# A decoder layer on eight cores: other places, waits and sums for the late modulation halves

## The chip, the cores and the metric

The kernel runs on the 8 cores of one Trainium2 chip. Each core computes 64 of the 512 positions and needs nothing from another core. The metric is device time in microseconds, that of the slowest core. A core has TensorE (matrix products), VectorE, ScalarE and GpSimd for the rest, and SyncE, which here only issues transfers. Each engine works through its own instructions in order; a DMA (a transfer between memory and the core's on-chip buffers) is issued by one of them, in its order, and runs on 16 DMA engines that they share. Engines wait for each other by semaphores.

## The reference

One decoder layer in float32 with 1024 features, 16 heads of 64, and a feed-forward width of 2816. A vector `c` gives six modulation rows of 1024 numbers: shift, scale and gate for the mixing part (`sh_m`, `sc_m`, `gt_m`) and for the feed-forward part (`sh_f`, `sc_f`, `gt_f`). Cut to what matters:

```
mod = silu(c) @ w_ada + b_ada                    # w_ada 1024 x 6144
sh_m, sc_m, gt_m, sh_f, sc_f, gt_f = split(mod, 6)
h = rmsnorm(x, g_mix) * (1 + sc_m) + sh_m
proj = h @ w_in                                  # 1024 x 2840: queries, keys, values of two head groups
o_a = moba_attention(...)                        # 8 heads, blocks of keys
o_b = nsa_attention(...)                         # 8 heads, compressed, selected and window branch
x = x + gt_m * (concat(o_a, o_b) @ w_out)
h = rmsnorm(x, g_ffn) * (1 + sc_f) + sh_f
gate, up = split(h @ w_gu, 2)                    # 1024 x 5632
x = x + gt_f * ((silu(gate) * up) @ w_down)      # 2816 x 1024
```

The keys and values of the compressed branch are windows of 32 positions, flattened, with a position embedding added, through two dense layers (`compress`). Softmax logits have a bias that depends on the distance of query and key.

## The kernel before

**Stages.** Each core reads all weights once. Phase 1 (TensorE from about 20 to 73 us) projects all 512 positions to the compressed branch's inputs and to half the keys, while the first two modulation rows are computed; phase 2 gives the other keys and values and the core's own queries; phase 3 (to about 140 us) the remaining values. In phases 1 to 3 every block of weight rows `w` (24 of them, 8 a phase) is split by ScalarE (`w_high`) and VectorE (`w_low`) into a high and a low part, and TensorE makes three products of it (`tokens`). Between phase 3's products stand the four products of the compression's first layer (`hidden`). Then follow the attention (to about 180 us), the output projection (`project`), and the feed-forward part: 24 blocks of gate/up weights and 11 of down weights.

**Late halves.** Four of the six modulation rows are needed late. Their weights are read in 32 pieces called halves (`ada_l[h]`, 128 x 1024, 8 to a row). VectorE adds each, times one number per partition, to `acc_l` (`late(h)`, line 736, counted in `s_lc`); after eight, TensorE sums over the partitions (`reduce_late`, line 1139) and VectorE stores the row (`mod_late`, line 754). The rows come in the order `V_GTM`, `V_SCF`, `V_SHF`, `V_GTF`. Halves 0 to 7 have places of their own: four in `ring_a`, two in `VA`, two in `biasb`. From half 8 on all go through the four places of `ring_a`, and their load waits until the half before in the same place is added.

**The order of the loads.** SyncE's queue is written out in lines 357 to 412. Its loads are `mainw(j)` (1 MB: first modulation rows, queries, compression `w1`, output projection `wo`), `keyval(w)` (the weight rows of phases 1 to 3), `late(h)`, `offset(v)` (the bias row that `acc_l` starts with) and `ffn(f)`. A load whose place is not free holds back all behind it. GpSimd issues the first nine feed-forward blocks (line 453), each ring of buffers behind one wait; it also moves the phase 1 keys and values into `Kst` and adds the position embedding, which gives `R` (lines 435 to 447). The feed-forward blocks use 18 places: `ringz`, `ringc`, `ringm`, `ringn`, the four of `main`, the two of `ring_a`. `ringc` lies over the bytes of `xs`, `kcE`, `Kst` and `R`, whose lives end earlier. `biasb` is filled with the second head group's bias by ScalarE (`bias_fill(1)`, line 604).

## Time and profile before

| | us |
|---|---|
| median of 2 runs (270.03 to 270.06) | 270.04 |
| the profiled execution | 268.98 |
| its span, slowest core (core 6) | 266.9 |
| spans of the eight cores | 263.6 to 266.9 |
| TensorE busy | 226.3 (85%) |
| VectorE busy | 122.9 (46%) |
| ScalarE busy | 87.9 (33%) |

The core read 83.64 MB in its span, 315 GB/s. The page's slices (40 of 6.7 us) show the DMA engines at 9 tenths or more from 7 us to the end but for three slices between 113 and 133 us, and the lowest rates there, 275 and 246 GB/s.

How to read it: a share of busy time is an average over stages with different limits. TensorE's ends are modelled, so a busy TensorE is not TensorE at its peak. The time of an execution is 2 us more than its span, for what lies around the first and the last instruction.

### The profile page before, as it was taken

The numbers are of one execution on the slowest core, as the hardware profiler recorded it, in microseconds if no ns is written. First come the engines' busy times: TensorE is split into PE (matmuls) and PEld (weight loads), VectorE is DVE, ScalarE is ACT, GpSimd is POOL, SyncE is SP. The second block draws the span as 40 slices with busy tenths as digits, with TensorE's granted clock in tenths as the row PEclk, the third lists the DMA queues.
The fourth block names the chain that finished last, engine by engine and source line by source line (L and its number), as shares of the span: only waits on it lengthen the run. The fifth ranks groups of instructions, "written<-read, shape, count | busy, mean of one in ns | idle before, by whom it ended". The sixth has DMA issues, their size and how long they took to land.

```text
span 266.9 us, 3327 instructions; the slowest of 8 cores (263.6 to 266.9 us)
## 1 busy us (share of the span) xinstructions
PE 226.3 (85%) x1280; PEld 133.6 (50%) x1280; DVE 122.9 (46%) x223; ACT 87.9 (33%) x174; POOL 21.1 (8%) x34
## 2 busy tenths in 40 slices
PE   0477999999999999999999886993999999666673
PEld 0155677668754687666785643431233334233342
DVE  0546387778437949448757879506501010100002
ACT  2813223323732186566337546242200000000000
POOL 5003000000409001000004020000000000000000
PEclk9997799999999999999999999997799999999999
DMA  6999999999999999998799999999999999999991
GB/s 166 303 336 340 322 339 329 336 325 321 330 276 381 321 344 324 335 298 275 246 308 314 342 345 346 342 346 347 341 351 315 315 335 345 328 359 339 357 332 45
DMA packets 18511, 84.72 MB, mean 317 GB/s; under 512 B 2443, under 2 KB 3116, under 8 KB 12608
## 3 DMA queue, kind: packets, MB, share of 16 engines
q1 hardware_dynamic: 15864, 72.76, 82.1%
q0 software_dynamic: 1808, 10.83, 12.1%
q10 hardware_dynamic: 824, 0.92, 1.1%
q8 instruction: 10, 0.16, 0.3%
q14 instruction: 5, 0.04, 0.1%
HBM read 83.64 MB, written 0.33 MB: 315 GB/s over the span
## 4 chain that ended last, share of the span: by engine, by line
DMA 54%; PE 28%; DVE 7%; SPq 5%; issue 2%; ACT 2%; DVEq 0%; ACTq 0%
DMA ring_a<-ada_l_dram 15%; DMA main<-dn_dram 12%; DMA ringc<-gu_dram 10%; DMA main<-wq_dram 9%; PE ps L1035 9%; DMA VA<-ada_l_dram 7%; PE ps L1300 5%; PE ps L1177 3%; PE ps L1230 3%; SPq L346 2%; DVE acc_l L750 2%; PE ps L1134 1%; PE ps L1320 1%; PE ps L1107 1%; PE ps L1116 1%
## 5 line engine op out<-in xcount | busy, mean ns | idle before, releaser
L1035 PE MATMUL ps<-whi,hhi 128*128 128x512 f32 x96 | 40.5, 421 | 1.2 <-ACT VB L587 1.2
L1035 PE MATMUL ps<-whi,hlo 128*128 128x512 f32 x96 | 38.1, 397 | 0.0
L1035 PE MATMUL ps<-wlo,hhi 128*128 128x512 f32 x96 | 38.0, 396 | 0.0
L750 DVE SCALAR_TENSOR_TENSOR acc_l<-ring_a,silc,acc_l 128x1024 f32<-128x1024 f32 x24 | 30.7, 1280 | 3.2 <-DMA ring_a<-ada_l_dram 2.6
L485 ACT ACTIVATE whi<-wraw 128x512 fp32r<-128x512 f32 (+1 forms) x20 | 14.2, 712 | 31.4 <-PE ps L1035 18.9
L732 DVE TENSOR_TENSOR wlo<-wraw,whi 128x512 fp32r<-128x512 f32 (+1 forms) x20 | 16.7, 833 | 17.1 <-ACT whi L485 17.1
L1035 PEld LDWEIGHTS ps<-whi,hhi 128*128 128x128 f32 x96 | 18.3, 191 | 12.0 <-issue 6.1
L1035 PEld LDWEIGHTS ps<-whi,hlo 128*128 128x128 f32 x96 | 18.3, 191 | 4.3
L1035 PEld LDWEIGHTS ps<-wlo,hhi 128*128 128x128 f32 x96 | 18.4, 191 | 3.2
L974 DVE TENSOR_TENSOR actn<-ps,sil 128x512 f32<-128x512 f32 (+1 forms) x3 | 1.9, 647 | 38.2 <-ACT sil L678 38.2
L981 DVE TENSOR_TENSOR h<-ps,mod 128x256 f32<-128x256 f32 x2 | 0.8, 421 | 30.9 <-PE ps L1320 30.9
L1300 PE MATMUL ps<-ringz,xof 128*64 128x512 f32 (+1 forms) x64 | 14.3, 600 | 0.7 <-ACT xof L671 0.7
L630 ACT ACTIVATE PT<-ps 128x512 f32<-128x512 f32 x12 | 7.1, 597 | 15.6 <-PE ps L1116 15.6
L1116 PE MATMUL ps<-shp,L 128*128 128x128 f32 x48 | 7.4, 281 | 5.0 <-DVE L L910 3.4
L678 ACT ACTIVATE sil<-ps 128x512 f32<-128x512 f32 (+1 forms) x3 | 1.7, 562 | 30.3 <-PE ps L1300 30.3
L1116 PEld LDWEIGHTS ps<-shp,L 128*128 128x128 f32 x48 | 5.3, 141 | 12.2 <-DVE L L910 7.2
L1320 PE MATMUL ps<-main,actT 128*64 128x256 f32 x64 | 7.8, 385 | 4.1 <-DMA main<-dn_dram 4.1
L496 ACT ACTIVATE hhi<-buf,sh 128x512 fp32r<-128x512 f32 x8 | 5.8, 724 | 13.5 <-DVE buf L722 13.5
L996 PE MATMUL ps<-main,silc 128*32 128x256 f32 x128 | 9.6, 421 | 0.5 <-DVE sh L714 0.5
L1320 PE MATMUL ps<-ringm,actT 128*64 128x256 f32 x48 | 5.8, 385 | 4.4 <-DMA ringm<-dn_dram 4.4
L1300 PEld LDWEIGHTS ps<-ringz,xof 128*64 128x64 f32 x64 | 4.8, 150 | 9.1 <-issue 7.8
L681 ACT ACTIVATE actT<-ps 128x512 f32<-128x512 f32 (+1 forms) x3 | 1.7, 562 | 22.5 <-PE ps L1286 22.5
(185 smaller groups left out, 369.1 us busy)
## 6 DMA issues: line engine op xcount, KB each, us to landing
ring_a<-ada_l_dram SPq DMA_DIRECT2D x28, 512.0 KB, 16.8
main<-ada_e_dram SPq DMA_DIRECT2D x8, 1024.0 KB, 17.4
main<-wq_dram SPq DMA_DIRECT2D x4, 1024.0 KB, 23.4
main<-w_dram SPq DMA_DIRECT2D x4, 1024.0 KB, 18.1
main<-wo_dram SPq DMA_DIRECT2D x4, 1024.0 KB, 10.0
ringz<-gu_dram POOLq DMA_DIRECT2D x4, 1024.0 KB, 18.3
main<-gu_dram SPq DMA_DIRECT2D x4, 1024.0 KB, 25.9
main<-dn_dram SPq DMA_DIRECT2D x4, 1024.0 KB, 32.5
```

The costliest lines, as they stand in the source:

```text
L485: nc.scalar.activation(split(0, w), raw_slot(w), ACT.Copy).then_inc(s_whi, 1)
L496: nc.scalar.activation(hhi[:, kk, :], tb(kk), ACT.Identity, bias=s_).then_inc(s_hhi, 1)
L630: nc.scalar.activation(PT[:, t % 8, :], T_BANK[t % 2][:, :], ACT.Copy).then_inc(s_PTe, 1)
L732: TT(split(1, w), raw_slot(w), split(0, w).bitcast(F32), ALU.subtract).then_inc(s_wlo, 1)
L750: ins = STT(acc_l[:, :], w_, s_, acc_l[:, :], ALU.mult, ALU.add)
L996: mm = MM(MISC[q:q + 32, 256:512], view(silc[:, k:k + 1], [[0, 32]]), main[:, main_slot(e), 256 * k:256 * k + 256], start=(k < 4), stop=(k ...
L1035: mm = MM(bank[:, :], H[h][:, kk, P * t:P * t + P], split(p, w)[:, c0:c0 + 512], start=(kk == 0 and i == 0), stop=(kk == KD - 1 and i == 2))
L1116: mm = nc.tensor.transpose(T_BANK[t % 2][:, P * j:P * j + P], L[:, t % 4, P * j:P * j + P], ident)
L1177: mm = MM(MISC[64 * kv:64 * kv + 64, 0:256], R[:, kv, c, :, :].rearrange("p g n -> p (g n)"), main[:, main_slot(I_C + j), 512 * c4 + 256 * ...
L1230: mm = MM(O_BANK[64 * a:64 * a + 64, :], mixT[:, kk, :], main[:, main_slot(j), c:c + HALF], start=(kk == 0), stop=(kk == KD - 1))
L1300: mm = MM(ps[1 + 2 * (s % 2) + b][64 * a:64 * a + 64, 0:w], h2T[:, kk, :], f_slot(f)[:, c:c + w], start=(kk == 0), stop=(kk == KD - 1))
L1320: mm = MM(Y_BANK[b][64 * a:64 * a + 64, 0:256], actT[:, i, :], f_slot(f)[:, c:c + 256], start=(i == 0), stop=(i == N_HID - 1))
```

## The change

Late halves get two further places, `late_x`, in the space of `xs` and of the moved keys and values (`kcE`, `Kst`), and they use the two places in `biasb` a second time. A table, `LATE_PLACE`, says which place each half has: 12 and 13 are in `biasb`, 14, 15, 20 and 21 in `late_x`, all others from 8 on in `ring_a`. A half's load now waits for the half that was in its place before (`late_before`); halves 14 and 15 wait until `R` is built, and for half 4 or 5, with which they share a semaphore. ScalarE fills `biasb` after 14 halves are added instead of 8, and GpSimd loads `ringc` only after 22 are. The last two places of `ring_a` are freed in the other order. VectorE adds halves 14 and 15 one after the other and stores the second row sooner; TensorE sums that row after the second `hidden` instead of the third.

```diff
--- before.py
+++ after.py
@@ -164,6 +164,9 @@
 
         with ExitStack() as c:
             xs = sb("xs", [P, KD, SEQ], F32, c)
+
+        with ExitStack() as c:
+            late_x = sb("late_x", [P, 2, D], F32, c)
         with ExitStack() as c:
             kcE = sb("kcE", [P, 2, 2, KW], F32, c)
             Kst = sb("Kst", [P, 2, 2, KW], F32, c)
@@ -198,8 +201,20 @@
         LATE_AT = [(ring_a[:, i // 2, D * (i % 2):D * (i % 2) + D]) for i in range(4)]
         LATE_AT += [VA[:, 2 * i:2 * i + 2, :].rearrange("p j n -> p (j n)") for i in range(2)]
         LATE_AT += [biasb[:, 2 * i:2 * i + 2, :].rearrange("p j n -> p (j n)") for i in range(2)]
-        late_slot = lambda h: LATE_AT[h if h < 8 else h % 4]
-        late_sem = lambda h: (s_al[h], 16) if h < 8 else (s_al[h % 4], 16 * ((h - 8) // 4 + 2))
+        LATE_AT += [late_x[:, i, :] for i in range(2)]
+        LATE_PLACE = [*range(8), 0, 1, 2, 3, 6, 7, 8, 9, 0, 1, 2, 3, 8, 9] + [i % 4 for i in range(10)]
+        late_slot = lambda h: LATE_AT[LATE_PLACE[h]]
+
+        LATE_SEM = [p if p < 8 else p - 4 for p in LATE_PLACE]
+
+        def late_sem(h):
+
+            n = sum(LATE_SEM[i] == LATE_SEM[h] for i in range(h + 1))
+            return s_al[LATE_SEM[h]], 16 * n
+
+        def late_before(h):
+
+            return max(i for i in range(h) if LATE_PLACE[i] == LATE_PLACE[h]) + 1
 
         s_par, s_shc, s_rel, s_gl, s_w2, s_xo, s_off, s_gff, s_bvd, s_kstin = map(
             sem, "par_in shc_in rel_in gl_in w2_in xo_in offs_in gff_in bias_dram kcv_moved".split())
@@ -329,9 +344,13 @@
                     sp.dma_start(par[:, :], cols).then_inc(s_par, 16)
 
             def late(h):
-                if h >= 8:
-
-                    sp.wait_ge(s_lc, h - 7 if h < 12 else h - 3)
+                if h in (14, 15):
+
+                    sp.wait_ge(s_R, 4)
+                    sp.wait_ge(s_lc, h - 9)
+                elif h >= 8:
+
+                    sp.wait_ge(s_lc, late_before(h))
                 sp.dma_start(late_slot(h), ada_l[h]).then_inc(late_sem(h)[0], 16)
                 if h % KD == 5 and h < 3 * KD:
                     sp.wait_ge(s_lc, KD * (h // KD) + 1)
@@ -398,7 +417,7 @@
                 elif kind == "w":
                     sp.wait_ge(s_used, I_O + 1 + i)
                 else:
-                    sp.wait_ge(s_lc, 30 + 2 * i)
+                    sp.wait_ge(s_lc, 32 - 2 * i)
                 if f < N_F - 1:
                     sp.dma_start(f_slot(f)[:, 0:f_width(f)], f_src(f)).then_inc(f_sem(f)[0], 16)
                 else:
@@ -455,6 +474,9 @@
                 if i == 0:
 
                     pool.wait_ge(*dict(z=(s_pw, N_KV), c=(s_kc, 1), m=(s_pvA, 1))[kind])
+                    if kind == "c":
+
+                        pool.wait_ge(s_lc, 22)
                 pool.dma_start(f_slot(f)[:, 0:f_width(f)], f_src(f)).then_inc(f_sem(f)[0], 16)
 
         @block.scalar
@@ -600,7 +622,7 @@
             w_high(2 * KD + 2)
             w_high(2 * KD + 3)
 
-            act.wait_ge(s_lc, 8)
+            act.wait_ge(s_lc, 14)
             bias_fill(1)
             w_high(2 * KD + 4)
             k_std(1)
@@ -846,14 +868,14 @@
             w_low(2 * KD + 2)
             k_sums(6)
             k_sums(7)
-            late(14)
+            late(14, 15)
             w_low(2 * KD + 3)
-            late(15)
+            mod_late(V_SCF, ADA)
+            late(16)
             w_low(2 * KD + 4)
             k_norm(1)
             w_low(2 * KD + 5)
-            mod_late(V_SCF, ADA)
-            late(16, 17)
+            late(17)
             w_low(2 * KD + 6)
             late(18)
             w_low(2 * KD + 7)
@@ -1206,7 +1228,7 @@
                 mm.then_inc(s_pw, 1)
                 if kk < 4:
                     hidden(kk)
-                    if kk == 2:
+                    if kk == 1:
                         reduce_late(V_SCF, ADA)
                 elif kk == 4:
                     pe.wait_ge(s_gelu, 1)
```

SyncE's queue, from half 13 on (L335 before, L354 in the changed kernel; `biasb`, `late_x` and `ring_a` are places of halves, `KTb` and `wraw` of weight rows, `main` of `w1`). Before:

```order
L335 DMA ring_a<-ada_l_dram 128x1024 [waits ada_l_added]
L355 DMA offs<-off_dram 1x1024 [waits ada_l_added]
L346 DMA KTb<-wkv_dram 128x512 [waits w_lo]
L352 DMA main<-w_dram 128x2048 [waits main_used]
L335 DMA ring_a<-ada_l_dram 128x1024 [waits ada_l_added]
L346 DMA wraw<-wkv_dram 128x512 [waits w_lo]
L352 DMA main<-w_dram 128x2048 [waits main_used]
L335 DMA ring_a<-ada_l_dram 128x1024 [waits ada_l_added]
L346 DMA wraw<-wkv_dram 128x512 [waits w_lo]
L335 DMA ring_a<-ada_l_dram 128x1024 [waits ada_l_added]
L346 DMA wraw<-wkv_dram 128x512 [waits w_lo]
```

And now:

```order
L354 DMA biasb<-ada_l_dram 128x1024 [waits ada_l_added]
L374 DMA offs<-off_dram 1x1024 [waits ada_l_added]
L365 DMA KTb<-wkv_dram 128x512 [waits w_lo]
L371 DMA main<-w_dram 128x2048 [waits main_used]
L354 DMA late_x<-ada_l_dram 128x1024 [waits ada_l_added,R_built]
L365 DMA wraw<-wkv_dram 128x512 [waits w_lo]
L371 DMA main<-w_dram 128x2048 [waits main_used]
L354 DMA late_x<-ada_l_dram 128x1024 [waits ada_l_added,R_built]
L365 DMA wraw<-wkv_dram 128x512 [waits w_lo]
L354 DMA ring_a<-ada_l_dram 128x1024 [waits ada_l_added]
L365 DMA wraw<-wkv_dram 128x512 [waits w_lo]
```

The loads stand in the same order; the places of halves 13, 14 and 15 and what they wait for are others.

VectorE, in phase 3, from the last sums over the keys' squares on (`acc_l` is the sum of the halves, `wlo` the low part of weight rows, `rsb` the second modulation row, `buf` the keys). Before:

```order
L770 TENSOR_REDUCE kstat<-VA 128x4 x2
L750 SCALAR_TENSOR_TENSOR acc_l<-ring_a,silc,acc_l 128x1024
L732 TENSOR_TENSOR wlo<-wraw,whi 128x512
L750 SCALAR_TENSOR_TENSOR acc_l<-ring_a,silc,acc_l 128x1024
L732 TENSOR_TENSOR wlo<-wraw,whi 128x512
L777 RECIPROCAL kstat<-kstat 128x4x4
L781 TENSOR_TENSOR buf<-buf,kstat 128x256 x4
L732 TENSOR_TENSOR wlo<-wraw,whi 128x512
L763 SCALAR_TENSOR_TENSOR rsb<-ps,gff 128x512
L747 SCALAR_TENSOR_TENSOR acc_l<-ring_a,silc,offs 128x1024
L750 SCALAR_TENSOR_TENSOR acc_l<-ring_a,silc,acc_l 128x1024
L732 TENSOR_TENSOR wlo<-wraw,whi 128x512
```

And now:

```order
L792 TENSOR_REDUCE kstat<-VA 128x4 x2
L772 SCALAR_TENSOR_TENSOR acc_l<-late_x,silc,acc_l 128x1024 x2
L754 TENSOR_TENSOR wlo<-wraw,whi 128x512
L785 SCALAR_TENSOR_TENSOR rsb<-ps,gff 128x512
L769 SCALAR_TENSOR_TENSOR acc_l<-ring_a,silc,offs 128x1024
L754 TENSOR_TENSOR wlo<-wraw,whi 128x512
L799 RECIPROCAL kstat<-kstat 128x4x4
L803 TENSOR_TENSOR buf<-buf,kstat 128x256 x4
L754 TENSOR_TENSOR wlo<-wraw,whi 128x512
L772 SCALAR_TENSOR_TENSOR acc_l<-ring_a,silc,acc_l 128x1024
L754 TENSOR_TENSOR wlo<-wraw,whi 128x512
```

Half 15 stands right behind half 14, the second row and half 16 ahead of the weight rows that half 15 followed, and half 17 behind the keys.

## Rows read from the trace of the kernel before

**Rows 1.** Spans of cores: first to last instruction, mean granted TensorE clock.

```profile
core 6: 266.9 us, clock 0.972
...
core 2: 266.2 us, clock 0.977
...
core 4: 263.6 us, clock 0.979
```

**Rows 2.** Chain that ended last, core 6, after 227 us: start, length, what.

```profile
227.31 31.79 DMA main<-dn_dram
...
259.15 3.27 PE ps L1320 x28
```

**Rows 3.** Windows, core 6: length, busy by engine (count), TensorE clock, DMA share, GB/s.

```profile
240.00:250.00 10.00, 6.50 (x53) 3.49 (x51) 0.00 (x0) 0.49 (x1) 0.00 (x0) 1.00 1.00 347
```

**Rows 4.** Windows, core 6, columns as above.

```profile
20.00:60.00 40.00, 38.23 (x246) 27.09 (x245) 26.82 (x47) 12.29 (x21) 2.24 (x4) 0.91 1.00 332
115.00:130.00 15.00, 15.00 (x87) 10.09 (x84) 9.74 (x14) 9.81 (x17) 0.00 (x0) 1.00 0.78 261
130.00:140.00 10.00, 10.00 (x58) 8.20 (x57) 6.27 (x12) 3.88 (x7) 0.12 (x1) 1.00 1.00 303
```

**Rows 5.** Windows, 115 to 130 us, cores 2 and 4 in this order.

```profile
115.00:130.00 15.00, 15.00 (x86) 10.12 (x81) 9.87 (x15) 10.05 (x18) 0.00 (x0) 1.00 0.95 338
115.00:130.00 15.00, 15.00 (x83) 10.45 (x82) 10.51 (x16) 10.47 (x18) 0.00 (x0) 1.00 0.91 330
```

**Rows 6.** Windows, 127 to 128 us, cores 6 and 4 in this order.

```profile
127.00:128.00 1.00, 1.00 (x6) 0.83 (x5) 0.56 (x1) 0.41 (x1) 0.00 (x0) 1.00 0.02 8
127.00:128.00 1.00, 1.00 (x6) 0.84 (x5) 1.00 (x2) 0.00 (x0) 0.00 (x0) 1.00 1.06 406
```

**Rows 7.** Waits of SyncE's queue: waited for, us in total, times, longest.

```profile
SPq L335 <- DVE acc_l L750: 58.0, 16, 8.8
```

**Rows 8.** Timeline, SyncE's queue, late halves 13, 18 and 20: start, length, operation.

```profile
91.65 0.33 SPq L335 DMA_DIRECT2D ring_a<-ada_l_dram  x1
...
114.23 0.33 SPq L335 DMA_DIRECT2D ring_a<-ada_l_dram  x1
...
125.57 0.33 SPq L335 DMA_DIRECT2D ring_a<-ada_l_dram  x1
```

**Rows 9.** DMA issues, all of the execution: count, KB each, us to landing.

```profile
ring_a<-ada_l_dram SPq DMA_DIRECT2D x28, 512.0 KB, 16.8
...
main<-wo_dram SPq DMA_DIRECT2D x4, 1024.0 KB, 10.0
```

**Rows 10.** Timeline, VectorE: sums of halves 12 and 13, 14, 19, 21.

```profile
101.94 2.67 DVE L750 SCALAR_TENSOR_TENSOR acc_l<-ring_a,silc,acc_l 128x1024 f32<-128x1024 f32 x2
...
112.92 1.28 DVE L750 SCALAR_TENSOR_TENSOR acc_l<-ring_a,silc,acc_l 128x1024 f32<-128x1024 f32 x1
...
131.63 1.28 DVE L750 SCALAR_TENSOR_TENSOR acc_l<-ring_a,silc,acc_l 128x1024 f32<-128x1024 f32 x1
...
137.59 1.28 DVE L750 SCALAR_TENSOR_TENSOR acc_l<-ring_a,silc,acc_l 128x1024 f32<-128x1024 f32 x1
```

**Rows 11.** Timeline, TensorE: second product of the compression.

```profile
114.00 1.95 PE L1177 MATMUL ps<-main,R 128*64 128x256 f32 x16
```

**Rows 12.** Timeline, GpSimd: sums of moved keys, first feed-forward loads.

```profile
80.00 6.48 POOL L447 TENSOR_TENSOR R<-Kst,par 128x512 f32<-128x512 f32 x4 [8.37 <-DMA Kst<-kcE]
...
139.88 2.14 POOL L458 DMA_DIRECT2D ringz<-gu_dram  x4 [38.47 <-PE ps L1035]
```

**Rows 13.** Timeline, ScalarE: copy of the fourth phase 3 weight rows.

```profile
115.89 0.63 ACT L485 ACTIVATE whi<-wraw 128x512 fp32r<-128x512 f32 x1 [4.26 <-DMA wraw<-wkv_dram]
```

**Rows 14.** Timeline of TensorE and window 258 to 260 us, core 2.

```profile
256.82 3.12 PE L1320 MATMUL ps<-main,actT 128*64 128x256 f32 x16 [1.92 <-DMA main<-dn_dram]
259.73 2.46 PE L1320 MATMUL ps<-ring_a,actT 128*64 128x256 f32 x16
258.00:260.00 2.00, 2.00 (x12) 1.20 (x10) 0.00 (x0) 0.00 (x0) 0.00 (x0) 0.50 0.10 39
```

## The prediction

> **What bounds the kernel now.** I read the spans of the cores first, then the chain that ended last, then the DMA share of its end, then the same share back in time until it was not full.
>
> The slowest core ends at 266.9 us, core 4 at 263.6 [rows 1]. The end of the slowest core is a chain of transfers: a load of the down projection is 31.8 us under way, and TensorE then needs 3.3 us for what is left [rows 2]. In 240 to 250 us TensorE is busy for 6.50 us of 10 while the DMA engines are full at 347 GB/s [rows 3]. So the end is set by when the stream of weights has passed, not by TensorE. A microsecond in which the stream stands still anywhere before comes out at the end, as long as the buffers hold enough to catch it.
>
> Where did it stand still? From 20 to 60 us core 6 moves 332 GB/s; from 115 to 130 us only 261 GB/s at a share of 0.78 [rows 4]. In the same 15 us core 2 moves 338 and core 4 330 GB/s [rows 5]. The reader is to see that the core which ends 3.3 us earlier (core 4) is one that lost nearly nothing here. In the worst microsecond, 127 to 128, core 6 moves 8 GB/s and core 4 406 GB/s [rows 6].
>
> The cause is on SyncE's queue, which issues in order: it waited 58.0 us in 16 places for VectorE to consume a late half [rows 7]. Issued at 91.65, 114.23 and 125.57 us, the halves 13, 18 and 20 each came out right after such a wait [rows 8]. Everything behind them waited too, the first two output projection loads among them.
>
> **The change part by part.** *Places.* Half 12 now waits for half 6 instead of half 8, 13 for 7, 14 and 15 for the keys having been moved and added up, 16 to 19 for 8 to 11, 20 and 21 for 14 and 15, 22 to 25 for 16 to 19. Each wait except those from half 26 on is released 2 to 6 halves earlier. The order of the queue itself is the same row for row: only tiles and waits differ, so no load overtakes another, and none lands earlier while the stream is full.
>
> Core 6 is short of (332 - 261) GB/s x 15 us = 1065 KB in that stretch; at 332 GB/s that is **3.2 us** [rows 4]. Cores 2 and 4 are short of next to nothing [rows 5]. Whether all of it closes depends on supply. A half is 512 KB and an output projection load 1024 KB [rows 9], so 1.6 and 3.2 us at 332 GB/s. With the 3.2 us recovered, what ran out at 127.3 us runs out at 124.1. Behind it stand six halves (20 to 25) and three projection loads, 6 x 1.6 + 3 x 3.2 = 19 us of work. Half 20 needs half 14 added, which ended at 112.92 + 1.28 = 114.20 us, and half 21 half 15 [rows 10]; the projection loads need the second, third and fourth product of the compression, of which the second ends at 114.00 + 1.95 = 115.95 us [rows 11] and the others about 6 and 11 us later. Half 25 needs half 19 added, at 131.63 + 1.28 = 132.9 [rows 10]. Each release is earlier than its turn in the stream, so it lasts to 143 us, and GpSimd's feed-forward loads are issued from 139.88 on [rows 12]. I take all of the 3.2 us. The bounds: 0, if the release that matters is another one; 5.0, if from 115 to 140 us the stream reached the 347 GB/s of its end, (347 - 261) x 15 + (347 - 303) x 10 = 1730 KB at 347 GB/s [rows 3, 4].
>
> The row shows 332 GB/s as the rate of a core while all eight stream [rows 4], and over 400 only while other cores stand [rows 6]. The Trainium skill (HBM Reference, Access) says that two cores share a memory domain, about 358 GB/s each when both stream, and more when one streams alone. By its 358 the shortfall of core 6 would be (358 - 261) x 15 = 1455 KB, which is 4.1 us; the sum above keeps the row's rate.
>
> *The wait for the moved keys.* GpSimd's sums end at 80.00 + 6.48 = 86.5 us [rows 12]. SyncE stood anyway until 91.65 for half 13 [rows 8], and the stream was full then, so this costs 0.
>
> *VectorE's order and TensorE's.* Halves 14 and 15 now run together and TensorE reduces them after its second compression product instead of its third. That product ends at 115.95 us [rows 11]. Half 15 was loaded just before the weight rows on which ScalarE waited until 115.89 [rows 13]; the rows are 256 KB or 0.8 us, so it landed near 115.1 and its sum ends near 116.4. TensorE, which waited for nothing in that product's loop, stands about **0.5 us**. It costs the phase 0.5 us and the end nothing: it is hidden by the 3.5 us of each 10 in which TensorE waits for the down projection [rows 3]. If that cover were gone it would cost its full 0.5. The other moves on VectorE keep its work (1.28 us a half) and fill gaps in which it waited for ScalarE, so 0.
>
> *Added waits.* ScalarE's second bias tile waits for half 13 added, 101.94 + 2.67 = 104.6 us [rows 10], and is written after the weight rows of 115.89 [rows 13]: 0. GpSimd's second pair of loads waits for half 21, added at 137.59 + 1.28 = 138.9 us [rows 10], and stands behind the pair of 139.88: 0 [rows 12]. The first of SyncE's last two ring loads waits for half 31 instead of 29, two sums or 2.6 us later, with 7 loads (22 us) of work just issued ahead of it: 0.
>
> *Late next.* With the stream 3.2 us ahead the first down projection load would be used without a wait, and from the second on TensorE again waits for each. The buffers are freed by TensorE as before, and a load was 31.8 us under way [rows 2], so 28 us remain in flight.
>
> *The tail.* Being early is not enough. Core 2 lost nothing at 115 to 130 either, yet it ends at 266.2 [rows 1, 5]. Its last 32 products took 3.12 + 2.46 us [rows 14] against 3.3 us on core 6 [rows 2]: the granted clock was 0.50 of full from 258 to 260 us, so 1.2 instead of 2.4 GHz, after a wait of 1.9 us for the load before [rows 14]. That is **2.3 us**. One of the two early cores shown has it, and the time is that of the slowest of eight.
>
> *Sum.* Core 6 would end at 266.9 - 3.2 = 263.7, beside core 4 at 263.6. If no core has the slow tail, the span is about 264; if core 2 keeps it, 266.2. Between these ends I take the middle, 264.9, since the rows show one core of each kind: 2.0 us less. The profiled execution took 268.98 us with its span of 266.9, so it would be 267.0; the runs' median is 1.06 above that execution, at 270.04, and 2.0 less is **268.0 us**.
>
> **The rivals.**
>
> 1. *The gap only moves.* The words of the change speak of rows ahead of halves, but the queue's order is unchanged; if the stream was dry for want of the projection's buffers, freed by TensorE, it stays dry later. For it: halves 26 to 31 wait as before. Against: half 20, not a projection load, was the one on which the stream stood at 125.57 [rows 8]. It gives between 0.7 us less and, with TensorE's 0.5 and some tenths of scatter, 0.8 us more: 269.3 to 270.8.
>
> 2. *Slower by the clock.* A core that waits longer before its last product falls to 1.2 GHz in its last 32 products. It costs the 2.3 us worked out above, and decides from the point where the recovered lead of that core is below 2.3 us; with none recovered and core 6 hit, 270.04 + 2.3 = 272.3 us. For it: core 2 was hit once [rows 14]. Against: cores 4 and 6 end without it [rows 1, 2], and the work ahead of the tail is not changed.
>
> 3. *More than the shortfall.* The upper bound above, by a stream that no core interrupts any more, and no slow tail: 270.04 - 5.0 = 265.0. For it: 303 GB/s from 130 to 140 us may be the end of the same disturbance [rows 4]. Against: even core 4 ends no earlier than 263.6 [rows 1]. By the share that the Trainium skill states (HBM Reference, Access) the first 15 us alone would give 4.1; the trace's full stretches, 332 and 347 GB/s, stay below it [rows 3, 4].
>
> **How the numbers follow.** The forecast case has 0.58, from 266.8 (no slow tail) to 269.3 (core 2 as it was). The gap that moves has 0.20. Slower by the clock has 0.08, between 270.8 and 272.3. More than the shortfall has 0.10, around 265.0. The last 0.04 is for a wait that no row shows, over 2% slower. The range from 265.5 to 271.0 takes in the first two cases and the near edges of the others, and leaves out not quite 2 in 10. About 2%, 5.4 us, is what a measurement of this kernel can tell from no change: faster than 264.6 has 0.04, less than half of the third rival; slower than 275.4 has 0.04; within it 0.92.
>
> **What would show it.** Right: core 6 at 325 GB/s or more from 115 to 130, half 12 issued before 84 us, half 18 before 105, half 20 near 114; TensorE waiting about 0.5 us for VectorE near 116; its waits in the down projection about 3 us earlier; spans of the cores closer together. Wrong: a stretch of low share between 130 and 176 us, half 18 still issued after 110, a wait of TensorE near 116 of over 2 us, or the DMA share below 0.95 after 200 us. If the slowest core has the 1.2 GHz tail, the gain is there and hidden behind it.

## The result, and the profile after

The changed kernel takes 268.25 us in the median of 13 executions, against 270.03 for the kernel before on the same chip (12). The ratio is **0.9951, 95% interval [0.9931, 0.9970]**: 1.3 us less (0.8 to 1.9), real, but within the 2% that counts as no change. (The ratio compares the means; the two medians lie 1.8 us apart.) One execution of the 13, at 288.4 us, in which four cores had a granted clock near 0.82, is not in the ratio, and so it is with four later executions in which the cores of one half of the chip ended over 1% behind the others. In two later comparisons the same kernel had 0.9961 and 0.9955. The forecast was 268.0, and 2.0 us less: the level was met, while the difference lies just beyond the interval.

Spans and granted clocks of the profiled execution of the changed kernel (270.4 us):

```profile
core 1: 264.9 us, clock 0.987
core 2: 265.7 us, clock 0.987
core 3: 268.4 us, clock 0.967
core 4: 265.8 us, clock 0.924
...
core 6: 265.9 us, clock 0.973
```

Seven cores lie within 1.0 us of each other, where the two early ones of before ended 2.6 us ahead of the next [rows 1]. Core 6 ends 1.0 us earlier than before, core 4 2.2 us later.

Windows of core 6, columns as in [rows 3]:

```profile
115.00:130.00 15.00, 15.00 (x89) 9.85 (x88) 9.34 (x14) 9.41 (x16) 0.00 (x0) 1.00 1.01 340
130.00:140.00 10.00, 10.00 (x57) 8.15 (x56) 6.73 (x13) 3.40 (x5) 0.00 (x0) 1.00 0.99 315
240.00:250.00 10.00, 6.73 (x57) 3.49 (x51) 0.00 (x0) 0.49 (x1) 0.00 (x0) 1.00 0.99 335
```

The gap is closed: 340 GB/s where [rows 4] had 261, and the share is full in all three windows. TensorE still waits in the down projection, 6.73 us busy of 10, as in [rows 3].

SyncE's queue on core 6, halves 12, 18, 20 and 21 (the lines answer to [rows 8]):

```profile
76.73 1.32 SPq L354 DMA_DIRECT2D biasb<-ada_l_dram  x1
...
104.73 0.96 SPq L354 DMA_DIRECT2D ring_a<-ada_l_dram  x1
...
114.28 0.33 SPq L354 DMA_DIRECT2D late_x<-ada_l_dram  x1
...
117.89 0.33 SPq L354 DMA_DIRECT2D late_x<-ada_l_dram  x1
```

Half 18 goes out at 104.73 instead of 114.23, half 20 at 114.28 instead of 125.57, where the stream had stood. The waits of this queue for VectorE to add a half were 58.0 us [rows 7] and, for the first half of a row, which has its own line,

```profile
SPq L335 <- DVE acc_l L747: 22.6, 3, 10.8
```

in the kernel before. In the changed kernel, core 6 again, they are:

```profile
SPq L354 <- DVE acc_l L772: 35.3, 12, 12.1
...
SPq L354 <- DVE acc_l L769: 10.8, 1, 10.8
```

Of 80.6 us 46.1 are left, but the share in the windows shows that they no longer let the stream run dry.

TensorE at the end of core 3, and the window 258 to 260 us of that core (they answer to [rows 14]):

```profile
253.36 1.95 PE L1342 MATMUL ps<-main,actT 128*64 128x256 f32 x16 [1.37 <-DMA main<-dn_dram]
257.42 5.32 PE L1342 MATMUL ps<-main,actT 128*64 128x256 f32 x32 [2.11 <-DMA main<-dn_dram]
262.57 1.89 PE L1342 MATMUL ps<-ring_a,actT 128*64 128x256 f32 x16
258.00:260.00 2.00, 2.00 (x12) 1.08 (x10) 0.00 (x0) 0.00 (x0) 0.00 (x0) 0.50 0.45 182
```

This is the slow tail, now on the core that sets the time: behind a wait of 2.11 us the next two blocks take 5.32 us (3.7 at the full clock), for more than half of that at a granted clock of 0.50, the lower of the two levels. The core ends 2.5 us behind the next one, but the tail is the smaller part of that. The last load, half a block, has landed on core 3 at 262.37 us, on core 0 at 260.52. From there to the end core 3 takes 6.1 us and core 0 5.3. So against core 0 the stream is 1.9 us later and the tail costs 0.8. Core 6 has the same form one block earlier (at 254.82) and ends with the others.

### The profile page after: what moved, and what is told of

The parts are those of the page before. It is cut to its first block, busy times and chain, and to the rows that moved or that the text cites. A ratio compares the mean times of both kernels' runs of the same rounds, so it can differ in the third digit from the quotient of the medians.

```text
span 268.4 us, 3330 instructions; the slowest of 8 cores (264.9 to 268.4 us)
## 1 busy us (share of the span) xinstructions
PE 231.0 (86%) x1280; PEld 136.6 (51%) x1280; DVE 123.2 (46%) x223; ACT 87.8 (33%) x174; POOL 21.8 (8%) x34
## 4 chain that ended last, share of the span: by engine, by line
DMA 41%; PE 40%; DVE 9%; ACT 4%; SPq 3%; issue 2%; DVEq 0%; ACTq 0%
DMA main<-dn_dram 14%; PE ps L1322 11%; PE ps L1057 9%; DMA wraw<-wkv_dram 9%; DMA ring_a<-ada_l_dram 7%; DMA KTb<-wkv_dram 7%; DMA xs<-xT_dram 3%; PE ps L1199 3%; PE ps L1252 3%; PE ps L1342 2%; DVE acc_l L772 2%; PE ps L1129 1%; PE ps L1156 1%; DVE acc_l L769 1%; PE ps L1138 1%
## 5 line engine op out<-in xcount | busy, mean ns | idle before, releaser
L772 DVE SCALAR_TENSOR_TENSOR acc_l<-ring_a,silc,acc_l 128x1024 f32<-128x1024 f32 x18 | 23.0, 1280 | 1.8 <-DMA ring_a<-ada_l_dram 1.4
L1322 PE MATMUL ps<-ringz,xof 128*64 128x512 f32 (+1 forms) x64 | 15.4, 637 | 0.7 <-ACT xof L693 0.7
L1342 PE MATMUL ps<-main,actT 128*64 128x256 f32 x64 | 9.2, 445 | 4.0 <-DMA main<-dn_dram 4.0
L1018 PE MATMUL ps<-main,silc 128*32 128x256 f32 x128 | 10.3, 446 | 2.1 <-DVE sh L736 1.7
L1342 PEld LDWEIGHTS ps<-main,actT 128*64 128x64 f32 x64 | 5.1, 161 | 8.1 <-DMA main<-dn_dram 5.4
L1199 PE MATMUL ps<-main,R 128*64 128x256 f32 x64 | 9.1, 435 | 0.0
```

The lines of the kernel that those rows point to most:

```text
L772: ins = STT(acc_l[:, :], w_, s_, acc_l[:, :], ALU.mult, ALU.add)
L1018: mm = MM(MISC[q:q + 32, 256:512], view(silc[:, k:k + 1], [[0, 32]]), main[:, main_slot(e), 256 * k:256 * k + 256], start=(k < 4), stop=(k ...
L1199: mm = MM(MISC[64 * kv:64 * kv + 64, 0:256], R[:, kv, c, :, :].rearrange("p g n -> p (g n)"), main[:, main_slot(I_C + j), 512 * c4 + 256 * ...
L1322: mm = MM(ps[1 + 2 * (s % 2) + b][64 * a:64 * a + 64, 0:w], h2T[:, kk, :], f_slot(f)[:, c:c + w], start=(kk == 0), stop=(kk == KD - 1))
L1342: mm = MM(Y_BANK[b][64 * a:64 * a + 64, 0:256], actT[:, i, :], f_slot(f)[:, c:c + 256], start=(i == 0), stop=(i == N_HID - 1))
```

## The experiments

The table has the GB/s of every core from 115 to 130 us in one profiled execution of each kernel, taken from the windows, and each core's span below it.

| | 0 | 1 | 2 | 3 | 4 | 5 | 6 | 7 | mean |
|---|---|---|---|---|---|---|---|---|---|
| before | 280 | 303 | 338 | 277 | 330 | 267 | 261 | 332 | 298 |
| spans | 266.6 | 266.5 | 266.2 | 266.7 | 263.6 | 266.5 | 266.9 | 263.6 | 265.8 |
| before, second execution | 318 | 268 | 276 | 309 | 270 | 322 | 282 | 245 | 286 |
| spans | 264.9 | 266.9 | 267.7 | 265.8 | 267.0 | 264.3 | 266.8 | 267.3 | 266.3 |
| changed | 335 | 340 | 328 | 334 | 328 | 333 | 340 | 341 | 335 |
| spans | 265.8 | 264.9 | 265.7 | 268.4 | 265.8 | 264.9 | 265.9 | 265.1 | 265.8 |
| places only | 336 | 337 | 340 | 338 | 338 | 338 | 337 | 335 | 337 |
| order only | 337 | 320 | 310 | 311 | 320 | 332 | 339 | 309 | 322 |
| later release | 189 | 126 | 132 | 188 | 157 | 196 | 182 | 122 | 162 |

### The change taken apart

**The changed kernel again**, unedited. 

> The changed kernel itself, beside the other three on the same chip. Both theories: about 0.995 of the kernel before, 268 to 269 us; 115 to 130 us at 325 GB/s or more on every core. It is the yardstick of the others, and its spread shows how much the slowest of eight cores scatters.

Measured: 269.17 us (11 executions) against 270.3 (23), ratio 0.9961 [0.9935, 0.9987]; the eight cores at a mean of 338 GB/s from 115 to 130 us. Averaged over all executions of this comparison the mean core ends at 265.88 us instead of 266.48, 0.6 us earlier, and the slowest at 267.25 instead of 268.36, 1.1 earlier. So the gain has two parts: all cores a little, and the slowest a little more because the cores lie closer together. (The two single profiles have the same mean of spans, 265.8, which shows how little one execution says of half a microsecond.)

**The places alone**: sums and reduction in the order of before.

```diff
-            late(14, 15)
-            w_low(2 * KD + 3)
-            mod_late(V_SCF, ADA)
-            late(16)
+            late(14)
+            w_low(2 * KD + 3)
+            late(15)
             w_low(2 * KD + 4)
             k_norm(1)
             w_low(2 * KD + 5)
-            late(17)
+            mod_late(V_SCF, ADA)
+            late(16, 17)
...
-                    if kk == 1:
+                    if kk == 2:
                         reduce_late(V_SCF, ADA)
```

> The further places and their waits alone: VectorE's order and TensorE's reduction as in the kernel before. Theory (the time comes from the loads released earlier): the stream has no gap from 115 to 130 us (325 GB/s or more on core 6 and on the slowest core), time as the changed kernel within 0.3%. Rival (the order of the sums is what counts): half 20 and 21 still late, under 300 GB/s from 115 to 130, time as before within 0.2%.

Measured: 268.94 us (7), ratio 0.9951 [0.9932, 0.9970]; 337 GB/s in the mean.

**The order alone**: the kernel before with only the two hunks on VectorE and TensorE. 

> The order of VectorE's sums and TensorE's earlier reduction alone, with the four places of before. Worked out from the trace of before: half 18 would be issued at 114.2, 19 at about 116.5, 20 at about 120, 21 at about 125, against 114.2, 118.5, 125.6 and 127.0 before. Theory (a load released ahead of its turn costs nothing, whatever releases it): most of the gap closes, over 315 GB/s from 115 to 130, time 0.995 to 0.998 of before. Rival (the further places are needed for the gain): under 300 GB/s there and time as before, 0.998 to 1.002.

Measured: 268.76 us (12), ratio 0.9952 [0.9928, 0.9976]; 322 GB/s in the mean, and 328 from 130 to 140 us, where the kernel before and the changed one have 308 to 312. VectorE and SyncE's queue on core 3 show how the order does it without a new place (half 16 added, half 20 issued):

```profile
119.72 1.28 DVE L747 SCALAR_TENSOR_TENSOR acc_l<-ring_a,silc,offs 128x1024 f32<-128x1024 f32 x1
...
121.03 0.33 SPq L335 DMA_DIRECT2D ring_a<-ada_l_dram  x1
```

In the kernel before the same core had them so:

```profile
124.39 1.28 DVE L747 SCALAR_TENSOR_TENSOR acc_l<-ring_a,silc,offs 128x1024 f32<-128x1024 f32 x1
...
125.69 0.33 SPq L335 DMA_DIRECT2D ring_a<-ada_l_dram  x1
```

Half 16's sum, 4.7 us earlier, frees the place of half 20 4.7 us earlier. What the order leaves open it mostly makes up in the next 10 us. So the two halves of the change do the same thing; either is enough, and they don't add up.

**A later release**: the kernel before, with halves 18 to 20 waiting for one sum more.

```diff
-                    sp.wait_ge(s_lc, h - 7 if h < 12 else h - 3)
+                    sp.wait_ge(s_lc, h - 7 if h < 12 else h - 2 if h in (18, 19, 20) else h - 3)
```

> The kernel before, with the loads of halves 18, 19 and 20 each waiting for one half more. Worked out from the trace of before: they would be issued at 118.4, 125.5 and 126.9 instead of 114.2, 118.5 and 125.6, and the first output projection load at 127.6 instead of 119.3. Theory (what the stream stands still in 115 to 130 us comes out at the end, one to one): the stream moves some 1.5 MB less in 115 to 130 us, 160 to 200 GB/s, and the time is 4 to 5 us longer, ratio 1.014 to 1.020. Rival (a gap there is caught up later, and the gain of the change is from something else): ratio under 1.006.

Measured: 277.15 us (5), ratio 1.0246 [1.0219, 1.0273], 6.6 us more. The window of core 6:

```profile
120.00:125.00 5.00, 5.00 (x30) 3.05 (x28) 4.68 (x9) 3.69 (x6) 0.00 (x0) 1.00 0.22 78
```

The loss was larger than expected, since the gap was: 162 instead of 298 GB/s over 15 us are 2040 KB a core, at 332 GB/s 6.1 us. With its size taken from the windows the rule holds: mean bytes not moved here, divided by the stream's rate, come out at the end. Over all executions the mean core ends 6.4 us later and the slowest 6.5. In the two profiled executions each core's end follows its own loss roughly: 3.6 us on core 6, which ends 4.9 later, and 8.0 on core 1, which ends 8.9 later and is the slowest. So a single core's loss tells of that core in that execution, and the mean of all tells of the kernel.

### Whose shortfall counts

**The kernel before, a second profiled execution.** 

> The kernel before as it is, for a second profiled execution of it: whether the gap of 115 to 130 us is the same in every execution. By the one profile so far its eight cores move 298 GB/s there in the mean and core 6 alone 261. If the gap belongs to the kernel, the mean is again 290 to 305, and which core is worst changes; a core's own shortfall (3.2 us on core 6) then says nothing of the slowest core. If it was that one execution, the mean is 320 or more and the gain of the change comes from elsewhere. Ratio 1.000 within 0.003.

Measured: ratio 0.9997 [0.9979, 1.0016]. Its cores 0 and 7 from 115 to 130 us, in this order:

```profile
115.00:130.00 15.00, 15.00 (x84) 10.15 (x81) 9.96 (x15) 10.16 (x18) 0.00 (x0) 1.00 0.92 318
115.00:130.00 15.00, 15.00 (x89) 10.03 (x86) 9.47 (x14) 9.35 (x17) 0.00 (x0) 1.00 0.82 245
```

The gap is there again (mean 286), but the cores have changed parts: core 7, which lost nothing in the first execution, is now the worst, and core 6 is in the middle. In both executions the spread is within the pairs of neighbours (0 and 1, 2 and 3, and so on): one core of each pair has 282 to 338 GB/s and the other 245 to 280. In the first the means of the four pairs are 292, 308, 299 and 297, and in its microsecond 127 to 128 the pairs have 131 and 344, 389 and 90, 406 and 41, 8 and 426 GB/s. In both executions the cores above 305 GB/s end at 263.6 to 265.8 us (but for core 2 of the first, with its slow tail), those below at 266.5 to 267.7. So within one execution a core's own shortfall orders the ends. But in the changed kernel, where none falls short, the cores end at about 265.5 and not at 263.6. What differs is seen in the table: in the kernel before cores 4 and 7 were served while their neighbours stood (406 GB/s in the worst microsecond [rows 6], and this for core 4 from 125 to 130 us):

```profile
125.00:130.00 5.00, 5.00 (x27) 3.81 (x24) 3.45 (x5) 2.32 (x4) 0.00 (x0) 1.00 0.89 342
```

That the early cores' lead was paid by their neighbours is what these rows suggest; no run sets it apart. The count in bytes does not need it. Added up over the windows, a core has read in the mean 41.13 MB by 130 us before (second execution 40.84), and 41.65 changed (again 41.67): 0.5 to 0.8 MB, 1.6 to 2.5 us. By 250 us it is 81.43 (81.19) against 81.86 (81.98).

**The last part of a load.** A core that waits for a load waits for its last part. Each load adds to its semaphore in 16 steps as its parts land, and the traces have the times of the steps (the lines in "The last blocks" show such a landing and the products behind it). The last load, in the mean of eight cores (us):

| | middle of the 16 parts | last part | span |
|---|---|---|---|
| before | 259.5 | 260.4 | 265.8 |
| before, second execution | 260.2 | 261.1 | 266.3 |
| changed | 258.2 | 260.2 | 265.8 |
| changed, again | 258.1 | 260.5 | 265.9 |

The middle of the parts lands 1.3 to 2.1 us earlier with the change, about what the bytes say, but the last part only 0.2 to 0.6. The difference arises in the gap. From 90 to 115 us the last part of SyncE's loads is 2.7 to 3.0 us behind the middle in the kernel before and 3.2 in the changed one. From 122 to 140 us it is 1.2 to 1.4 before and 3.3 to 3.4 changed, and from 200 to 250 us still 1.5 to 1.6 and 3.0 to 3.3. All 14 traces fall into these two groups: the five with the gap have 1.0 to 1.4 and then 1.1 to 1.6, the nine without it 2.9 to 3.6 and then 2.7 to 3.7. So the slowest parts of the stream catch up while the rest stands, and keep that to the end: of the 1.6 to 2.5 us that the gap cost in bytes it gave back most on the part for which TensorE waits. That is why the mean core gains 0.5 to 0.9 us and not 1.6 or more. Why some parts are slower is open.

### Whether the stream's time becomes the end's time

**Two loads less in the changed kernel**: halves 26 and 27 are not loaded; their sums use what lies there, so the gate row of the feed-forward part is another.

```diff
-            n = sum(LATE_SEM[i] == LATE_SEM[h] for i in range(h + 1))
+            n = sum(LATE_SEM[i] == LATE_SEM[h] for i in range(h + 1) if i not in (26, 27))
...
-                sp.dma_start(late_slot(h), ada_l[h]).then_inc(late_sem(h)[0], 16)
+                if h not in (26, 27):
+                    sp.dma_start(late_slot(h), ada_l[h]).then_inc(late_sem(h)[0], 16)
```

> The changed kernel without the loads of halves 26 and 27 (their sums are still made, of what an earlier half left in the place, so the last modulation row is another): 1024 KB less in the stream, after 140 us, nothing else. Theory (the end is set by when the stream has passed, also after the change): 1049 kB at 340 GB/s, 3.1 us less than the changed kernel, ratio to before about 0.984. Rival (after the change TensorE, the attention or the tail sets the end): under 1 us less, ratio 0.992 to 0.996.

Measured: 267.65 us (4, of which three are in the ratio), ratio 0.9900 [0.9853, 0.9946], some 1.5 us beyond the changed kernel's ratios instead of 3.1. The spans and the window 240 to 250 us of cores 5 and 6, in this order:

```profile
core 5: 262.1 us, clock 0.987
240.00:250.00 10.00, 6.54 (x56) 3.35 (x52) 0.00 (x0) 0.00 (x0) 0.00 (x0) 1.00 1.01 346
...
core 6: 267.7 us, clock 0.939
240.00:250.00 10.00, 10.00 (x77) 6.11 (x75) 1.16 (x2) 0.96 (x2) 0.00 (x0) 0.81 1.00 347
```

Core 5 has the 3 us. Core 6 has a granted clock of 0.81 (neither 0.50 nor 1.00, and held) from 201 us on. There TensorE is busy for 10 of 10 us: it no longer waits for weights. Its last load has landed 2.86 us before TensorE begins the products of it, on core 5 0.14 us before, so an earlier stream is worth nothing to core 6. Over the three executions of the ratio the ten spans with a mean clock over 0.95 average 262.6 us and the 14 under it 264.7, and the slowest core is one of the latter each time. Cores go to 0.81 in pairs of neighbours (4 and 5 in the profile of the changed kernel, while 6 and 7 stay at 1.00), other ones in other executions.

**The same cut in the kernel before.** 

> The kernel before without the loads of the late halves 26 and 27 (1049 KB a core; their sums read old data, so the gate row of the feed-forward part is other): the same cut as was made in the changed kernel, where cores at the full clock ended 3.1 us earlier and those at 0.81 of it 1 us, and the slowest 1.4. Theory (a microsecond of stream is worth a microsecond on a core at the full clock, and cores at 0.81 are held by TensorE from a lead of about 2 us on): full-clock cores 3 us earlier than before's, those at 0.81 1.5 to 2.5 us, the slowest 2 to 3: ratio 0.989 to 0.993. Rival (the kernel before has its end set by something else than the stream): within 0.5 us of 1.

Measured: 267.59 us (4), ratio 0.9904 [0.9878, 0.9931], 2.9 us less by the medians than the kernel before on the same chip (2.6 by the ratio), and the mean core 3.0. Here 30 of the 32 spans were at a mean clock over 0.95, averaging 263.5. A load less is worth its time in the stream. Spans over 0.95 are still about 1 us earlier with the change than without (262.6 against 263.5, on two chips whose kernel before has such spans at 266.6 and 266.5). But the slowest cores end alike. The clock can account for that, since 14 of 24 spans of the one kernel and 2 of 32 of the other were under 0.95, but the two ran on different chips, so it is not shown.

**A busier tail**: two products of other operands ahead of each of the down blocks 6 to 10, so that TensorE stands less. In the changed kernel:

```diff
                 f = N_GU + i // 2
+                if i in (10, 12, 14, 16, 18):
+                    for _ in range(2):
+                        MM(ps[6][0:64, 0:256], ones[:, 0:64], actT[:, 0:4, :].rearrange("p i t -> p (i t)"),
+                           start=True, stop=True)
```

> The changed kernel with two more products (128 x 64 by 256, of constants, into a free bank) ahead of the wait of each of the down projection's blocks 6 to 10, in TensorE's waits of 0.5 to 2.1 us. Theory (a part of the gain is hidden by the slowest core's fall to 1.2 GHz after a wait at the end): granted clock 1.00 on nearly all cores after 255 us, no core with over 2.5 us for 16 products there, spans of the cores within 1.5 us of each other, 0.5 to 1.5 us less than the changed kernel, ratio to before 0.989 to 0.993. Rival (the slow tail is not what makes the slowest core): ratio 0.995 to 0.998, spans as scattered as before.

And in the kernel before: 

> The same ten products in the kernel before. Theory: in the kernel before the core with the slow tail was seldom the last one, as the late cores had none, so 0 to 0.5 us less than before, ratio 0.998 to 1.000. Rival (the slow tail costs the slowest core as much there): 1 us or more less, under 0.997; and if the added products only delay the blocks behind them, over 1.001.

Measured: 272.30 us (12), ratio 1.0059 [1.0034, 1.0083], and 271.76 (12), 1.0028 [0.9998, 1.0059]. The first is slower, where I had expected faster, and the second is not told from no change. Four cores of the changed kernel with this edit, profiled execution:

```profile
core 3: 266.2 us, clock 0.966
core 4: 269.0 us, clock 0.925
core 5: 269.9 us, clock 0.938
core 6: 265.9 us, clock 0.974
```

On the cores at the full clock the slow tail is gone: no core of the six has a granted clock under 1.00 from 255 us to its last product, and they end within 0.7 us of each other. But they end no earlier than the ordinary ones of the changed kernel (the slowest span over 0.95 of an execution averages 267.2, 1.1 us below that of the kernel before, as without the edit). The landings say why: on these six cores the last load lands at 260.2 to 260.7 us, as in the changed kernel, and its products begin 0.05 to 0.19 us behind it. The two at 0.81 pay for the added work: over all executions 269.8 us for spans with a clock under 0.95, 266.1 for the others; in the kernel before 269.4 and 266.5. From the last landing to the end a full-clock core takes 5.1 to 5.5 us without a slow tail, and 5.8 to 6.2 with one in the changed kernel and its variants. So the slow tail costs 0.5 to 1.0 us there, less than the single profiles led me to think, and TensorE's slack is gone on a core at 0.81.

### The last blocks

**Down blocks in halves**: the block ahead of the last is issued in two halves of 512 KB with a semaphore each, as the last is already; in the second kernel the last four blocks are (its lines, cut).

```diff
-                if f < N_F - 1:
+                if f not in S_HALF:
...
-                if i == N_HID - 1:
-                    pe.wait_ge(s_last, 16)
+                if i % 2 and f in S_HALF:
+                    pe.wait_ge(S_HALF[f], S_VAL.get(f, 16))
```

> The changed kernel with the last load but one (the down block ahead of the last, 1024 KB) also issued as two halves of 512 KB with a semaphore each, as the last block already is; TensorE takes the first half as soon as it is there. In the profile of the changed kernel a full-clock core's TensorE starts that block at 258.05 us (core 0) right as it lands, finds the last block landed already and needs 1.95 + 1.90 us and 4 us behind them: the span ends 7.75 us after that landing. Theory (the end hangs on this landing, and TensorE has the last two blocks still to do): half a block, 0.95 us, can be done before it, so cores at the full clock end 0.5 to 0.95 us earlier and the time against the changed kernel of the same call is 0.2 to 0.9 us less (ratio to the kernel before 0.992 to 0.995). Rival (the halves land together, or the halves' shorter rows stream slower): no difference to 0.3 us more (0.996 to 0.998).

> As the kernel with two blocks in halves, but the last four down blocks. Theory (what counts is that TensorE is never behind the landing by more than a half block, and that its waits are shorter, so that it is less often at 1.2 GHz in the last blocks): the last product block in the slow 5.3 us form is seen on fewer of the eight cores (0 or 1, where the profiles so far had 1 to 3), and the time is at or 0.3 us below the kernel with two in halves, 0.991 to 0.994. Rival (shorter rows cost rate: 4 MB at 328 instead of 345 GB/s are 0.6 us): 0.996 to 0.999.

The changed kernel beside them: 

> The changed kernel as it is, to stand on the same chip beside the two kernels with blocks in halves. By its ratios so far (0.9951 and 0.9961) 0.994 to 0.997. Over the eight cores and all runs the mean core should end 0.6 to 1.0 us before that of the kernel before, and the slowest 1.1 to 1.7 us.

Measured: 270.37 us and 0.9959 [0.9932, 0.9985]; 270.34 and 0.9958 [0.9933, 0.9983]; the changed kernel 270.53 and 0.9955 [0.9934, 0.9976], its mean core 0.45 us before that of the kernel before and the slowest 1.2. No difference, which is what the rival gave, though not for its reasons. TensorE on core 3, two blocks in halves:

```profile
258.21 1.08 PE L1345 MATMUL ps<-main,actT 128*64 128x256 f32 x8 [0.54 <-DMA main<-dn_dram]
259.46 1.08 PE L1345 MATMUL ps<-main,actT 128*64 128x256 f32 x8 [0.16 <-DMA main<-dn_dram]
260.71 1.08 PE L1345 MATMUL ps<-ring_a,actT 128*64 128x256 f32 x8 [0.17 <-DMA ring_a<-dn_dram]
261.98 1.08 PE L1345 MATMUL ps<-ring_a,actT 128*64 128x256 f32 x8 [0.18 <-DMA ring_a<-dn_dram]
```

The groups of eight start in even steps of 1.25 us, and so do the landings. The last two loads of this core, with their issues at 232.7 and 235.1 us:

```profile
L428 SPq DMA_DIRECT2D ring_a<-dn_dram x2: 2380/2471/2562, 232.7 to 235.1; - x2
...
DMA to landing us min/median/max: 26.8/27.4/28.0
```

They land at 232.7 + 28.0 = 260.7 and 235.1 + 26.8 = 261.9 us. The four halves' last parts are in at 258.17, 259.42, 260.67 and 261.94, each 0.04 us before the group that waits for it. So TensorE waits for the stream up to its last eight products. In the kernels without this edit it is the same: where there is neither a slow tail nor a clock of 0.81, the last eight products begin 0.04 to 0.20 us behind the landing of the last half, as on core 0 of the changed kernel (landed 260.52, begun 260.69). The expectation had the last block landed already when the block ahead of it began, at 258.05; it landed 2.5 us later. The last block was in halves before, so splitting the others could gain at most the 0.2 us that TensorE is behind.

## Why the prediction was right, and where it was not

*The stream's gap closes.* Right, by its own marks: core 6 at 340 GB/s (325 was asked), half 12 at 76.73 us (before 84), half 18 at 104.73 (before 105), half 20 at 114.28 (near 114). The supply lasted, as reckoned, to GpSimd's feed-forward loads: the share from 130 to 140 us is 0.99. The first rival, that the gap only moves, is out: core 6 has a share of 0.97 or more in every 10 us from 140 to 250. What the prediction did not see is that the new order alone would do nearly as well as the new places: it gave the VectorE part 0.

*The 3.2 us.* This is the term that was mis-sized, in two steps. It was core 6's own loss, from one execution, taken as what the slowest core gets back. By the windows the mean shortfall against the changed kernel is (335 - 298) x 15 = 555 KB, at 332 GB/s **1.7 us** (2.2 from the second execution's 286), where 1.3 were measured on the slowest core (0.8 to 1.9). The second step is that a lead in bytes is not a lead of the last part: the mean core gained only 0.5 to 0.9 us, since the slowest parts of the stream had caught up in the gap. That 1.7 lies so near 1.3 is in part luck. The later release, at 6.1 us by the mean and 3.6 by core 6, gave 6.6; there the last part was 1.1 to 1.3 us behind the middle, hardly less than in the kernel before, so little more could be given back. The profile of before would have allowed this: the windows of all eight cores, and cores 4 and 7, which ran on while the others stood. The prediction read them as cores that had lost nothing, and made their end, 263.6, the mark for all. None of the changed kernel's cores reached it in the profiled execution.

*The middle of two ends.* 2.0 us less came out of a mean of 263.6 and 266.2. That the sum landed near the result is luck: the tail's half (2.3 us on one core of two) took back what the too large first term had given. The tail itself was too large as well. It was read from the length of the products, part of which passes while TensorE would have waited for the last load anyway. By the landings core 2 of the kernel before takes 6.9 us from its last load to its end where cores 4 and 7 take 5.1 to 5.2, so 1.7 us, and its last load lands 0.8 to 1.0 us after theirs. In the changed kernel and its variants a tail costs 0.5 to 1.0. What the prediction had no term for is the clock of 0.81 on some pairs, which holds a core at TensorE's pace once the stream leads far enough (with the change and two loads less such cores ended 2.4 us before those of the kernel before, 264.7 against 267.1, and the others 4.0).

*TensorE's 0.5 us.* The sum of half 15 ended where it was reckoned, 116.47 us (116.4):

```profile
115.19 1.28 DVE L772 SCALAR_TENSOR_TENSOR acc_l<-late_x,silc,acc_l 128x1024 f32<-128x1024 f32 x1 [0.94 <-DMA late_x<-ada_l_dram]
```

On core 6 TensorE came to it only at 116.95, without a wait; on six other cores it waited 0.16 to 0.89 us, as here on core 2:

```profile
116.31 1.08 PE L1167 MATMUL ps<-acc_l,ones 128*64 128x512 f32 x4 [0.67 <-DVE acc_l L772]
```

The cover held: TensorE still waits in the down projection.

*The added waits* cost nothing that shows: the places alone, with the moved keys', ScalarE's and GpSimd's waits, are as fast as the whole change.

*The other rivals.* More than the shortfall (265.0) did not come: the earliest core of the profiled execution ends at 264.9 and the slowest at 268.4. Its rule was a stream of 347 GB/s from 115 to 140 us; the row has 340 and 315 there. The Trainium skill (HBM Reference, Specifications (TRN2)) gives each of two cores that stream together about 358 GB/s. Here eight cores stream at 328 to 341 in this stretch and 335 to 347 in the down projection, so the rows' rate was the one to use, and by 358 the term would have been further off. Slower by the clock was right in mechanism (core 3) and too dear: a tail costs 0.5 to 1.0 us here and not 2.3, and all three comparisons of the changed kernel came out faster.

*TensorE's waits 3 us earlier* and *spans closer together*: the second yes (seven cores in 1.0 us), the first not: the last full block, which core 6 began at 259.15 [rows 2], begins at 257.1 to 258.1 us on the full-clock cores without a slow tail, 1.1 to 2.0 us earlier.

## What to carry to other kernels

Where cores share the memory and all are bound by their weight stream, size a gap by the mean of all cores' windows, not by the worst core's: a core that keeps up during a gap may be doing so on what its neighbour leaves. Take that as the upper end for a partial gap, and look at when the last part of each load lands, before the gap and behind it: what catches up in the gap does not come back when the gap is closed. An in-order queue behind too few places can be helped as well by making the consumer earlier as by adding places, and the two don't add up. Before cashing a lead of the stream, look how much slack the consumer has on the core whose clock is lowest.

## What the runs showed of the hardware that I had not expected

- In some executions a pair of neighbouring cores runs at a granted clock of 0.81 from about 200 us to the end (0.81 in every window from 210 to 258 us), while the other pair of the same half of the chip can be at 1.00 (cores 6 and 7 in the profile of the changed kernel). TensorE then fills 10 of 10 us in the down projection, 6.3 to 7.3 on a core at 1.00. In the kernel before and the changed one such cores end only 0.2 to 0.5 us later on average; with the change and two loads less 2.1, with the added products 3.0 to 3.7.
- The 0.50 stretch in the last blocks came behind waits of 1.9 to 2.9 us, but waits of 2.24, 2.63 and 3.13 us also passed without it. It cost 0.5 to 1.7 us from the last landing to the end.
- Of the 16 steps in which a load reports its landing the last comes 2.7 to 3.7 us behind the middle in a stream without a gap, and 1.0 to 1.6 after a gap. At the end of the stream two halves of 512 KB land 1.2 to 1.3 us apart, on all eight cores of all 14 traces.
- In the gap one core of each pair of neighbours kept 282 to 338 GB/s while the other had 245 to 280.
- The gap of the later release (162 GB/s in the mean over 15 us) cost the end its full time 130 us later, 6.6 us for 6.1: nothing in between absorbed it.
